# Seven products of halves in three more projections of a two-layer transformer kernel

## The chip, the cores and the metric

The kernel runs on one core of a Trainium2 chip, in float32 throughout. The metric is the time of one execution on the device in microseconds (us). Seven units of the core matter here: TensorE (PE, with its weight loads written PEld), VectorE (DVE), ScalarE (ACT), GpSimd (POOL), the DMA queue of SyncE (SP), the on-chip memory that the engines read and write (SBUF), and the accumulator banks that TensorE writes (PSUM, eight banks of 128x512 floats).

## The reference, cut to what matters

The input has 256 latent tokens and 256 context tokens, each of 1024 features. Two layers follow, each a mixer and a feed-forward part, then two further mixers with a dense and an expert feed-forward. Only these three matrix products are touched:

```
h @ w_in                  # first mixer ("proj0"): 512 tokens x 1024 x 3328 columns
concat(oa, ob) @ w_out    # first mixer's output ("wout0"): 512 x 1024 x 1024
h @ w_qkv                 # second mixer ("proj1"): of q | k | v, the 1024 key columns for 512 tokens
```

The first mixer's columns are attention queries and keys, then queries, two forget gates and an output gate of a gated recurrence, then values. Queries and keys of its attention go through an RMS norm and a rotation (in the kernel: "gqa").

## The kernel before, in words

**Units and the ring.** Activations lie transposed in SBUF, features on the 128 partitions: `H[:, k, t]` holds feature tile k (of 8) of token t, `X` the residual stream, `MIX` the mixer's output, `Y` scratch. Weights come as units of 1 MB (8 feature tiles x 256 columns) through `ring`, four slots in turn. The SP queue (L418) loads unit u when unit u-4 is done (semaphore `unit_done`), in the order of `STAGES` (L34). In the proj0 stage a unit of the first projection alternates with two units of the modulation weights: mod, proj0_j, mod, for j = 0 to 10. So the load of proj0_(j+1) waits for the first modulation unit of round j. Three more units of the projection (values) follow in another form (`tm_unit`).

**A plain unit** (`fm_unit`, L517) makes two tiles, each of 8 matmuls with 512 tokens as the moving side, 16 in all: `wout0` is four such units, the keys of `proj1` are four, `proj0` has 11. The modulation step of a round (`mod_step`, L513) is called after the first tile and after the unit. ScalarE copies the tiles out of PSUM (`copy_out`, L1128), with a Silu or Sigmoid for most of proj0; from round 3 on `gqa_step` (PE L713, ACT L1240) and VectorE's `gqa_prep` (L1590) norm and rotate queries and keys while later units run. For wout0 each half unit is taken by `take_tile` (L1132) as a square and a scaled copy; VectorE adds the squares (`sum_square`, L1481), and after the last tile TensorE makes the means (L476) and spreads them (L492) for `residual` (L1501).

**A unit of seven products** (`seven`, L559) is what `up0` and `swup` already do. The weights' four quarters (features x columns) and the activations' four quarters (features x tokens) are combined so that seven products of halves, each 4 matmuls with 256 tokens as the moving side, give what eight would. GpSimd makes four sums of weight quarters for each unit (`w_sums`, L2013: operations L2018, L2019, L2021, L2023); those of unit j+2 start when unit j is done. VectorE makes four sums of the activations once (`x_sums`, L1678), and four sums of the products for each unit (`c_sums`, L1692: L1700, L1703, L1705, L1708), the last of them after `unit_done`. ScalarE copies the first product out (L1162). TensorE waits for the weight sums (`sv_s`) after the second product. In the first unit of a stage the order differs: the sum products that need little of `x_sums` stand first.

**What stands around.** After the first attention comes the recurrence (`hgrn`): VectorE's `extend` (L1625, L1626, L1629, L1631), GpSimd's four copies (L2073), transposes (L777), and a norm whose last product `MIX` is what wout0 reads. After the modulated norm, `up0`.

Of the kernel before, what the change touches and what calls it, by code (L numbers as in the profile page):

```python
# [6 lines left out]
P = 128  # L7
# [23 lines left out]
SEVEN = ('up0', 'swup')  # L31
# [46 lines left out]
def build(nc, dram, out):  # L78
# [14 lines left out]
    with ctx:  # L93
# [172 lines left out]
        HALF_OF = {"wout0": 0, "wout1": 4, "twout0": 8, "twout1": 12}  # L266
# [9 lines left out]
        def mod_bank(n):  # L276

            return B[4 + 2 * (n % 2) if n < MOD_A else 4][:, 0:2 * P]
# [74 lines left out]
        def carried(d, h):  # L353
# [6 lines left out]
        WS = [[VT[:, i * 512:(i + 1) * 512].rearrange("p (k n) -> p k n", n=P) for i in range(4)],  # L360
              [b[:, i, :].rearrange("p (k n) -> p k n", n=P) for b in (PR, PTB) for i in range(2)]]

        def seven_at(name):

            return sum(units[s] for s in SEVEN[:SEVEN.index(name)])

        def x_quarter(b, s, n):

            return H[:, 4 * b:4 * b + 4, s * n:(s + 1) * n]
# [5 lines left out]
        def x_sum(i, n):  # L375

            return flat(MIX[:, 2 * i:2 * i + 2, :])[:, 0:4 * n].rearrange("p (k t) -> p k t", t=n)

        def c_parts(j, n):

            at = 6 * T * (j % 2)
            return flat(Y[:, :, :])[:, at:at + 6 * n].rearrange("p (i t) -> p i t", t=n)
# [83 lines left out]
        def _(pe):  # L466
# [5 lines left out]
            def norm(n, width, summed):  # L472
# [7 lines left out]
                if summed:  # L480
                    pe.wait_ge(S("norm_acc"), summed)
                    means(0, True, False)
                    pe.wait_ge(S(f"norm{n}_sq"), KT)
                    means(KT - 1, False, True).then_inc(S("norm_ms"), 1)
                else:
                    for k in range(KT):
                        pe.wait_ge(S(f"norm{n}_sq"), k + 1)
                        mm = means(k, k == 0, k == KT - 1)
                    mm.then_inc(S("norm_ms"), 1)
# [23 lines left out]
            def mod_step(n):  # L513

                mod_unit(n)
                if n > MOD_A:
                    mod_turn(n - 1)  # L517

# [17 lines left out]
            def tm_unit(u, tile, tts):  # L536

                w = unit(u).rearrange("p (k n) -> p k n", n=2 * P)
                for t in range(tts):
                    pe.wait_ge(lin_free, tile + t + 1)  # L540
                    for k in range(KT):
                        mm = pe.matmul(B[(tile + t) % 4][:, 0:2 * P], H[:, k, t * P:(t + 1) * P], w[:, k, :],  # L542
# [16 lines left out]
            def seven(name, width, ready):  # L559

                u0, n, per, o, x = base[name], width // 2, width // T, seven_at(name), 4 * SEVEN.index(name)

                def unit_of(j, it):
                    u, b0, sums = u0 + j, 4 * (j % 2), WS[j % 2]

                    def product(left, right, bank, half, wait=None):
                        for k in range(4):
                            if wait:
                                pe.wait_ge(S(wait[0]), wait[1] + wait[2] * k)
                            for lo, m in strips(n):  # L570
                                mm = pe.matmul(B[b0 + bank][lo:lo + m, half * n:(half + 1) * n], left[:, k, lo:lo + m], right[:, k, :],  # L571
                                               start=k == 0, stop=k == 3)
                        return mm

                    first = j == 0
                    unit(u, it)
                    if j >= 2:
                        pe.wait_ge(S("sv_c"), it * NSLOT + (o + j - 1))
                    product(w_quarter(u, 0, 0), x_quarter(0, 0, n), 0, 0, (ready, per, per) if first else None)\
                        .then_inc(S("sv_p1"), 1)  # L580
                    product(w_quarter(u, 0, 1), x_quarter(1, 0, n), 1, 0, (ready, 5 * per, per) if first else None)
                    pe.wait_ge(S("sv_s"), it * NSLOT + (o + j + 1))
                    if first:
                        product(sums[3], x_quarter(1, 1, n), 3, 0)
                        product(sums[0], x_sum(0, n), 2, 0, ("sv_x", x + 1, 0))
                    product(sums[1], x_sum(1, n), 1, 1, ("sv_x", x + 2, 0) if first else None).then_inc(S("sv_p"), 1)
                    if not first:
                        product(sums[0], x_sum(0, n), 2, 0)
                    product(sums[2], x_sum(2, n), 2, 1, ("sv_x", x + 3, 0) if first else None).then_inc(S("sv_p"), 1)
                    if not first:  # L590
                        product(sums[3], x_quarter(1, 1, n), 3, 0)
                    product(w_quarter(u, 1, 1), x_sum(3, n), 3, 1, ("sv_x", x + 4, 0) if first else None).then_inc(unit_done, 1)

                peel = FT % NSLOT
                for j in range(peel):
                    unit_of(j, 0)
                with pe.Fori(0, FT // NSLOT) as it:
                    for j in range(peel, peel + NSLOT):
                        unit_of(j, it)
# [113 lines left out]
            def gqa_step(i):  # L713

                if i < 6:
# [3 lines left out]
                    pe.matmul(B[6][:, 0:TC], mean_dh, MIX[:, i, :], start=True, stop=True).then_inc(S("gqa_ms"), 1)  # L719
# [311 lines left out]
            for j in range(11):  # L1031
                fm_unit(proj0_u(j), t0 + 2 * j, H, TC, ready=("norm0_out", 0, 2) if j == 0 else None, mod=MOD_A + 2 * j)
# [1219 lines left out]
```

## Time and profile before

| | us |
|---|---|
| median of three runs | 3529.87 (3523.51 to 3530.08) |
| the profiled execution | 3530.85 |
| its span | 3529.0 |
| TensorE busy | 3390.4 (96%) |
| TensorE weight loads | 2829.5 |
| VectorE busy | 804.8 |
| ScalarE busy | 690.1 |
| GpSimd busy | 323.7 |
| mean granted TensorE clock | 0.968 of full speed |

All times within the kernel are counted from the start of the span. An engine's busy time is the sum of its instructions; the chain of waits is followed back from the last instruction, and only work on it sets the end. A matmul in float32 stands in the rows as two instructions, so "x16" is 8 matmuls. A line of a timeline gives the start, the length of the merged group, the engine and source line, what is written and read, and in brackets how long the engine was idle before it and what released it.

### The profile page before, as it was taken

What the parts mean: (1) busy time and instruction counts of PE and PEld (TensorE: products, weight loads), DVE (VectorE), ACT (ScalarE), POOL (GpSimd) and SP (SyncE); (2) the same over time, 40 slices, a digit from 0 to 9 for tenths busy, and PEclk for the clock granted to TensorE, in tenths of its full rate; (3) what the DMA queues carried; (4) which work ended last, traced back from release to release, by engine and by line L of the source; (5) the groups of instructions that cost most, each with busy time, mean ns of one, the idle gap of its engine ahead of it and who ended that gap; (6) DMA issues with size and microseconds to landing.
All of it is one profiled execution on the core that took longest, in us unless ns stands there. A gap on an engine that the chain in (4) does not pass through costs nothing.

```text
span 3529.0 us, 79992 instructions
## 1 busy us (share of the span) xinstructions
PE 3390.4 (96%) x34474; PEld 2829.5 (80%) x34475; DVE 804.8 (23%) x1806; ACT 690.1 (20%) x1496; POOL 323.7 (9%) x317
## 2 busy tenths in 40 slices
PE   8999699999999999999999999989999999999998
PEld 4456658884557788787799887779999999988898
DVE  1114626650103321214232114220100010011000
ACT  2224122220113421212211112211111111101011
POOL 0000015540001010100075000000000000000000
PEclk9999689999899999999999999989999999999999
DMA  6446012222223244343344443339999999944476
GB/s 275 179 155 226 16 48 84 83 72 82 78 92 113 95 155 139 124 142 105 123 157 158 140 142 108 109 134 365 377 353 351 369 374 347 375 152 155 137 282 259
DMA packets 94771, 637.72 MB, mean 181 GB/s; under 512 B 10785, under 2 KB 11825, under 8 KB 38593
## 3 DMA queue, kind: packets, MB, share of 16 engines
q1 hardware_dynamic: 92048, 627.58, 48.8%
q0 software_dynamic: 2608, 8.49, 0.7%
q8 instruction: 87, 1.43, 0.2%
q14 instruction: 28, 0.22, 0.0%
HBM read 634.98 MB, written 1.05 MB: 180 GB/s over the span
## 4 chain that ended last, share of the span: by engine, by line
PE 94%; DVE 2%; ACT 2%; DMA 1%; issue 1%; SPq 0%; ACTq 0%; DVEq 0%
PE bank L949 20%; PE bank L528 20%; PE bank L621 19%; PE bank L571 11%; PE bank L642 5%; PE bank L542 4%; PE bank L909 2%; PE bank L476 2%; PE bank L502 1%; PE bank L678 1%; PE bank L964 1%; PE bank L660 1%; PE bank L667 1%; PE bank L1017 1%; DMA ring<-in_mod_a 1%
## 5 line engine op out<-in xcount | busy, mean ns | idle before, releaser
L621 PE MATMUL bank<-PROJ,ring 128*64 128x96 f32 (+2 forms) x7776 | 663.5, 282 | 1.0 <-ACT MIX L1466 0.4
L621 PEld LDWEIGHTS bank<-PROJ,ring 128*64 128x64 f32 (+1 forms) x7776 | 545.6, 147 | 116.9 <-issue 85.1
L528 PE MATMUL bank<-H,ring 128*128 128x256 f32 (+1 forms) x2336 | 620.6, 427 | 5.9 <-ACT H L1125 5.9
L528 PEld LDWEIGHTS bank<-H,ring 128*128 128x128 f32 x2336 | 445.1, 192 | 165.4 <-issue 111.3
L949 PE MATMUL bank<-MIX,ring 128*64 128x96 f32 x12544 | 524.1, 247 | 11.1 <-issue 10.9
L949 PEld LDWEIGHTS bank<-MIX,ring 128*64 128x64 f32 x12544 | 522.3, 138 | 13.3 <-issue 13.2
L949 PE MATMUL bank<-H,ring 128*128 128x256 f32 x896 | 193.7, 379 | 0.0
L949 PEld LDWEIGHTS bank<-H,ring 128*128 128x128 f32 x896 | 170.2, 190 | 23.4 <-issue 0.3
L642 PE MATMUL bank<-H,ring 128*128 128x256 f32 x768 | 177.7, 389 | 3.9 <-ACT PROJ L1196 3.7
L1876 DVE TENSOR_TENSOR PROJ<-SC,bank 128x96 f32 (+1 forms) x224 | 61.7, 275 | 483.4 <-ACT SC L1323 479.2
L642 PEld LDWEIGHTS bank<-H,ring 128*128 128x128 f32 x768 | 147.9, 195 | 28.0 <-issue 7.7
L542 PE MATMUL bank<-ring,H 128*128 128x256 f32 x704 | 158.7, 388 | 2.8 <-ACT PROJ L1130 1.7
L542 PEld LDWEIGHTS bank<-ring,H 128*128 128x128 f32 x704 | 136.4, 195 | 25.2 <-issue 6.1
L1323 ACT ACT_TABLE_LOAD x61 | 78.3, 1283 | 324.7 <-PE bank L949 302.1
L1323 ACT ACTIVATE SC<-bank 128x96 f32<-128x96 f32 (+1 forms) x224 | 59.8, 267 | 416.5 <-PE bank L949 415.9
L571 PE MATMUL bank<-H,ring 128*64 128x128 f32 (+1 forms) x1056 | 126.4, 315 | 3.7 <-ACT H L1125 2.8
L571 PEld LDWEIGHTS bank<-H,ring 128*64 128x64 f32 (+1 forms) x1056 | 107.9, 158 | 15.8 <-ACT H L1125 4.0
L1730 DVE SCALAR_TENSOR_TENSOR SC<-Y,par,SC 128x510 f32<-128x510 f32 x88 | 102.6, 1206 | 43.4 <-ACT SC L1170 40.4
L1484 DVE TENSOR_TENSOR H<-H 128x256 f32<-128x256 f32 (+1 forms) x48 | 29.0, 605 | 275.7 <-ACT H L1134 252.7
L571 PE MATMUL bank<-MIX,VT 128*64 128x128 f32 (+1 forms) x792 | 89.6, 308 | 0.0
L2004 DVE TENSOR_TENSOR X<-X,bank 128x512 f32<-128x512 f32 x28 | 19.2, 687 | 304.7 <-PE bank L1017 304.7
L909 PE MATMUL bank<-MIX,ring 128*128 128x256 f32 x384 | 83.4, 380 | 3.3 <-ACT MIX L1424 3.3
(318 smaller groups left out, 3138.2 us busy)
## 6 DMA issues: line engine op xcount, KB each, us to landing
ring<-in_moe_up SPq DMA_DIRECT2D x224, 1024.0 KB, 5.5
ring<-in_moe_down SPq DMA_DIRECT2D x128, 896.0 KB, 6.1
ring<-in_up SPq DMA_DIRECT2D x44, 1024.0 KB, 4.8
ring<-in_mod_b SPq DMA_DIRECT2D x40, 1024.0 KB, 5.5
ring<-in_tproj SPq DMA_DIRECT2D x32, 1024.0 KB, 4.8
ring<-in_proj SPq DMA_DIRECT2D x26, 1024.0 KB, 4.9
ring<-in_gates SPq DMA_DIRECT2D x24, 1024.0 KB, 4.8
ring<-in_down SPq DMA_DIRECT2D x32, 704.0 KB, 4.0
```

The lines of the kernel that those rows point to most:

```text
L476: mm = pe.matmul(B[7][:, c:c + 1], H[:, k, c * P:(c + 1) * P], mean_d[:, 0:1], start=first and c == 0, stop=last, skip_group_check=True)
L502: mm = pe.matmul(mod_bank(n)[lo:lo + 32, :], cs[:, k, :], w[:, k, :], start=k < 4, stop=k >= 4)
L528: mm = pe.matmul(B[(tile + t) % 4][:, 0:width], w[:, k, t * P:(t + 1) * P], src[:, k, 0:width], start=k == 0, stop=k == k_n - 1)
L542: mm = pe.matmul(B[(tile + t) % 4][:, 0:2 * P], H[:, k, t * P:(t + 1) * P], w[:, k, :], start=k == 0, stop=k == KT - 1)
L571: mm = pe.matmul(B[b0 + bank][lo:lo + m, half * n:(half + 1) * n], left[:, k, lo:lo + m], right[:, k, :], start=k == 0, stop=k == 3)
L621: mm = pe.matmul(B[bank][lo:lo + m, 0:width], w[:, k, lo:lo + m], src(s * half + k), start=s == 0 and k == 0, stop=s == 1 and k == half - 1)
L642: mm = pe.matmul(gate_bank(i)[:, 0:T], w[:, k, (i % 2) * P:(i % 2 + 1) * P], H[:, k, 0:T], start=k == 0, stop=k == KT - 1)
L909: mm = pe.matmul(B[tile % 4][:, 0:T], w[:, b, k, :], src(k), start=k == 0, stop=k == 3)
L949: mm = pe.matmul(B[(t0 + 2 * j + t) % 4][lo:lo + m, 0:n], w[:, k, t * P + lo:t * P + lo + m], src[:, k, 0:n], start=k == 0, stop=k == KT - 1)
L1323: act.activation(CONV[:, j % 2, 0, 0:width], src, ACT.Silu).then_inc(S("sw_s"), 1)
L1730: ins = dve.scalar_tensor_tensor(out=o, in0=u, scalar=col, in1=o, op0=ALU.mult, op1=ALU.add)
L1876: dve.tensor_tensor(PROJ[:, bass.ds(it * (NSLOT * width) + j * width, width)], g, up, ALU.mult)\
```

## The change

Three more stages take seven products in place of eight: the 11 feature-major units of proj0, the 4 of wout0, and the 4 key units of proj1. `seven` becomes `seven_unit`, called once for each unit, with the operands' places chosen by stage. Around it:

- In proj0 the modulation step stands between the third and fourth product (`between`), and a modulation step now does its small transposes (`mod_turn`) before its unit. Three PSUM banks turn among the units and a fourth holds the lone product, so a unit waits in its middle for the sums of the unit before it (`tight`).
- ScalarE's activations of proj0 read the summed tiles from SBUF, in place; `gqa_prep` is interleaved with `c_sums` on VectorE.
- GpSimd's first sum is written over a weight quarter in the ring; each sum now waits for the one before it. GpSimd also gets the sums for proj0 at the start, for wout0 beside the end of the recurrence, and those of up0's first two units after units 2 and 3 of wout0. Its two early bias loads wait for the end of proj0's unit 10.
- `c_sums` has five operations, the first of 256 columns, where it had four.
- In wout0 the tiles are taken after `c_sums` of their unit, and VectorE's adding of squares is put between the `c_sums`.

```diff
-SEVEN = ('up0', 'swup')
+SEVEN = ('proj0', 'wout0', 'up0', 'proj1', 'swup')
+SEVEN_UNITS = {'proj0': 11, 'wout0': 4, 'up0': 22, 'proj1': 4, 'swup': 22}
...
+            def seven_unit(name, j, it=0, ready=None, tight=False, between=None):
...
+                unit(u, it)
+                if q >= 2:
+                    pe.wait_ge(S("sv_c"), it * NSLOT + (q - 1))
+                if tight and q >= 1:
+                    pe.wait_ge(S("sv_c0"), q)
...
+                product(w_quarter(u, 0, 0), x_quarter(name, 0, 0), solo, 0, ...).then_inc(S("sv_p1"), 1)
+                product(w_quarter(u, 0, 1), x_quarter(name, 1, 0), pair[0], 0, ...)
+                pe.wait_ge(S("sv_s"), it * NSLOT + (q + 1))
+                if first:
+                    product(w_sum(u, q, 3), x_quarter(name, 1, 1), pair[2], 0)
+                    product(w_sum(u, q, 0), x_sum(name, 0), pair[1], 0, ("sv_x", x + 1, 0))
+                product(w_sum(u, q, 1), x_sum(name, 1), pair[0], 1, ...).then_inc(S("sv_p"), 1)
+                if between:
+                    between()
+                if tight and not first:
+                    pe.wait_ge(S("sv_c"), q)
...
-                fm_unit(proj0_u(j), t0 + 2 * j, H, TC, ready=("norm0_out", 0, 2) if j == 0 else None, mod=MOD_A + 2 * j)
+                seven_unit("proj0", j, ready="norm0_out" if j == 0 else None, tight=True, between=lambda: mod_step(MOD_A + 2 * j))
                 mod_step(MOD_A + 2 * j + 1)
...
-            wout("wout0", MIX, TC)
+            for j in range(4):
+                seven_unit("wout0", j)
...
-                fm_unit(u0 + 4 + j, t0 + 8 + 2 * j, H, TC)
+                seven_unit("proj1", j)
...
             for j in range(11):   # ScalarE
+                seven_head("proj0", j)
+                mod_row(MOD_A + 2 * j)
+                mod_row(MOD_A + 2 * j + 1)
+                seven_done("proj0", j)
...
+            x_sums("wout0")       # VectorE
+            for j in range(4):
+                c_sums("wout0", j)
+                for k in ((), (1,), (2, 3), (4, 5))[j]:
+                    sum_square(1, k, TC)
+            residual(1, TC, 5)
...
+                pool.tensor_tensor(s2, a11, a21, ALU.subtract).then_inc(S("sv_w"), 1)
+                pool.wait_ge(S("sv_w"), it * (3 * NSLOT) + (3 * q + 1))
+                pool.tensor_tensor(s0, a21, a22, ALU.add).then_inc(S("sv_w"), 1)
...
+            w_sums("proj0", 0)    # GpSimd
+            w_sums("proj0", 1)
+            for j in range(9):
+                sums_ahead("proj0", j)
...
-            pool.wait_ge(S("hg_mix"), 4)
-            w_sums("up0", 0, 0)
-            w_sums("up0", 1, 0)
+            pool.wait_ge(S("hg_dg"), 4)
+            w_sums("wout0", 0)
+            pool.wait_ge(S("hg_done"), B_HEADS)
+            w_sums("wout0", 1)
+            sums_ahead("wout0", 0)
+            sums_ahead("wout0", 1)
+            for j in range(2):
+                pool.wait_ge(unit_done, seven_u("wout0", 2 + j) + 1)
+                w_sums("up0", j)
```

## Rows read from the trace of the kernel before

**Rows 1.** The page: the chain that ended last, by engine.
```profile
PE 94%; DVE 2%; ACT 2%; DMA 1%; issue 1%; SPq 0%; ACTq 0%; DVEq 0%
```
**Rows 2.** Timeline of proj0, TensorE (start us, us): two tiles, a modulation step, then values.
```profile
65.20 7.11 PE L528 MATMUL bank<-H,ring 128*128 128x512 f32 x16
...
73.72 7.11 PE L528 MATMUL bank<-H,ring 128*128 128x512 f32 x16
...
243.18 14.06 PE L542 MATMUL bank<-ring,H 128*128 128x256 f32 x64
```
**Rows 3.** Timeline: wout0 on TensorE, and the means after it.
```profile
443.12 55.20 PE L528 MATMUL bank<-MIX,ring 128*128 128x512 f32 x128 [0.78 <-DVE MIX L1676]
...
498.15 1.90 PE L476 MATMUL bank<-cst,H 128*128 128x1 f32 x16
...
500.63 1.16 PE L492 MATMUL bank<-cst,stat 128*128 128x128 f32 x8 [0.57 <-DVE stat L1492]
501.82 1.29 DVE L1508 TENSOR_TENSOR Y<-Y,bank 128x512 f32<-128x512 f32 x2 [1.25 <-PE bank L492]
```
**Rows 4.** Timeline: copies of two key units of proj1 on ScalarE.
```profile
1014.00 1.09 ACT L1130 ACTIVATE PROJ<-bank 128x512 f32<-128x512 f32 x2 [13.07 <-PE bank L528]
1027.73 1.08 ACT L1130 ACTIVATE PROJ<-bank 128x512 f32<-128x512 f32 x2 [12.65 <-PE bank L528]
```
**Rows 5.** Timeline of up0: its units 0, 1 and 2 begin; a last sum.
```profile
522.88 4.54 PE L571 MATMUL bank<-H,ring 128*128 128x256 f32 x10 [2.00 <-ACT H L1125]
530.20 1.89 PE L571 MATMUL bank<-H,VT 128*128 128x256 f32 x8
538.84 3.62 PE L571 MATMUL bank<-H,ring 128*128 128x256 f32 x16
539.04 0.69 DVE L1708 TENSOR_TENSOR Y<-Y,bank 128x512 f32<-128x512 f32 x1 [0.59 <-PE bank L571]
550.92 3.62 PE L571 MATMUL bank<-H,ring 128*128 128x256 f32 x16
```
**Rows 6.** Timeline: proj0's first tile, and the first modulation unit.
```profile
45.70 10.04 PE L528 MATMUL bank<-H,ring 128*128 128x512 f32 x16 [2.00 <-ACT H L1125]
55.67 1.07 PE L502 MATMUL bank<-ring,MIX 128*32 128x256 f32 x16
```
**Rows 7.** A load of a unit on SP, and GpSimd's and VectorE's work beside wout0.
```profile
457.30 41.52 SPq L418 DMA_DIRECT2D ring<-in_up  x4
457.79 0.69 DVE L1484 TENSOR_TENSOR H<-H 128x512 f32<-128x512 f32 x1 [14.72 <-ACT H L1134]
462.19 1.26 POOL L2018 TENSOR_TENSOR VT<-ring 128x512 f32<-128x512 f32 x1 [48.89 <-DMA ring<-in_up]
464.63 1.27 POOL L2021 TENSOR_TENSOR VT<-VT,ring 128x512 f32<-128x512 f32 x1
464.72 1.73 DVE L1484 TENSOR_TENSOR H<-H 128x512 f32<-128x512 f32 x1 [6.24 <-ACT H L1134]
465.99 1.59 POOL L2023 TENSOR_TENSOR VT<-ring,VT 128x512 f32<-128x512 f32 x1
```
**Rows 8.** One microsecond: busy PE, PEld, DVE, ACT, POOL; granted clock, DMA share, GB/s.
```profile
949.00:950.00 1.00, 0.01 (x1) 0.01 (x1) 1.00 (x3) 0.63 (x1) 0.00 (x0) 0.66 0.56 225
```
**Rows 9.** The chain in order of time: means and their spreading, later.
```profile
504.42 13.83 PE bank L476 x64
...
518.81 2.09 PE bank L492 x8
```
**Rows 10.** Timeline: end of the recurrence.
```profile
409.20 4.09 POOL L2073 COPY SC<-SCB 32x512 f32<-32x512 f32 x4 [406.08 <-ACT SC L1255]
409.54 1.10 DVE L1626 TENSOR_TENSOR Y<-Y,PROJ 128x512 f32<-128x512 f32 x1
414.59 0.15 DVE L1631 TENSOR_TENSOR DEC<-PROJ 128x4 f32<-128x4 f32 x1
```
**Rows 11.** Timeline: reciprocal of a gqa step on VectorE.
```profile
136.76 3.35 DVE L1598 RECIPROCAL SC<-SC 128x512 f32<-128x512 f32 x1 [13.67 <-ACT SC L1249]
```

More of the change, by code:

```diff
@@ L28 @@
 MOD_A = 8
-SEVEN = ('up0', 'swup')
+SEVEN = ('proj0', 'wout0', 'up0', 'proj1', 'swup')
+SEVEN_UNITS = {'proj0': 11, 'wout0': 4, 'up0': 22, 'proj1': 4, 'swup': 22}
+SEVEN_WIDTH = {'proj0': 512, 'wout0': 512, 'up0': 512, 'proj1': 512, 'swup': 256}
 MOD_P = 22
@@ new lines, in seven_banks, with seven_parts @@
+        def seven_banks(name, j):
+            n = SEVEN_WIDTH[name] // 2
+            if name == "proj0":
+                return (0, 0) if j == 0 else (4, (j % 2) * n), [((3 * j + 1 + i) % 4, 0) for i in range(3)]
+            b0 = 4 * ((j + (name == "proj1")) % 2)
+            return (b0, 0), [(b0 + 1 + i, 0) for i in range(3)]
+        def seven_parts(name, j):
+            n, q = SEVEN_WIDTH[name] // 2, seven_at(name) + j
+            if name in ("up0", "swup"):
+                at = 6 * T * (q % 2)
+                c = flat(Y[:, :, :])[:, at:at + 6 * n].rearrange("p (i t) -> p i t", t=n)
+                return c[:, 0:4, :], c[:, 4:6, :]
+            d, e = {"proj0": (PROJ[:, 2 * j * TC:2 * (j + 1) * TC], SC[:, 2 * TC + (q % 2) * TC:2 * TC + (q % 2 + 1) * TC]),
+                    "wout0": (PROJ[:, (10 + 2 * (j % 4)) * TC:(12 + 2 * (j % 4)) * TC], PROJ[:, (8 + q % 2) * TC:(9 + q % 2) * TC]),
+                    "proj1": (flat(K1[:, 2 * (j % 4):2 * (j % 4) + 2, :]), SC[:, (q % 2) * TC:(q % 2 + 1) * TC])}[name]
+            return d.rearrange("p (i t) -> p i t", t=n), e.rearrange("p (i t) -> p i t", t=n)
@@ L557, in pairs @@
                         fm_unit(u0 + j, t0 + 2 * j, H, width, it, 2 * NSLOT)
[L559 to L592, printed above, removed]
@@ L1930, in _ @@
             modulate(0, TC)
-            gqa_prep()
+            x_sums("proj0", "norm0_out")
+            gqa_weight()
+            for j in range(11):
+                c_sums("proj0", j)
+                if 3 <= j < 10:
+                    gqa_prep(j - 3)
             attention(0)
@@ L1943, in _ @@
             modulate(4, TC)
+            x_sums("proj1", "norm4_out")
+            for j in range(4):
+                c_sums("proj1", j)
             attention(1)
@@ L2088, in _ @@
                     pool.wait_ge(S("merged"), KT)
-                    w_sums("swup", 0, 0)
-                    w_sums("swup", 1, 0)
-                    sums_ahead("swup")
+                    w_sums("swup", 0)
+                    w_sums("swup", 1)
+                    with pool.Fori(0, FT // NSLOT) as it:
+                        for j in range(NSLOT):
+                            sums_ahead("swup", j, it)
     return nc
```

291 lines of the change are left out of this document (173 added, 118 removed).

## The prediction

> **What bounds the kernel now.** I read the chain of waits by engine first: TensorE makes 94% of it [rows 1], so a matmul saved there is time saved, unless something takes its place at that spot. I then read the timeline of each stage that is changed. Proj0 is unbroken TensorE work: tiles start 8.52 us apart, a modulation step lying between them [rows 2]. wout0 runs from 443.12 to 498.15, that is 55.03 us or 13.76 per unit, and TensorE goes straight on to the means [rows 3]. The keys of proj1 take 13.73 per unit (1027.73 - 1014.00) [rows 4]. No engine but TensorE is on the path there. In up0, which already takes seven products, unit 1 starts at 538.84 and unit 2 at 550.92, 12.08 apart, also unbroken [rows 5]. So half-size products cost no extra weight-load time here, and the form works at its full worth of 7/8.
>
> **The gain.** A unit falls from 13.76 to 12.08, 1.68 less. Proj0: 11 x 1.68 = 18.5. wout0: 4 x 1.68 = 6.7. Keys: 4 x (13.73 - 12.08) = 6.6. Together 31.8. The modulation step (8.52 - 6.88 = 1.64) and the gqa step are moved, not shortened, and I take them as before.
>
> **First unit of proj0.** It waits for the normed activations, tile by tile. Before, the first tile and this wait take 55.67 - 45.70 = 9.97, 3.1 more than 6.88 [rows 6]. The first unit of up0, which waits for the same ScalarE work, takes 538.84 - 522.88 = 15.96, 3.9 more than 12.08 [rows 5]. Loss 0.8.
>
> **The ring and GpSimd in proj0.** The load of proj0_(j+1) is issued when the first modulation unit of round j is done. Call s the moment at which TensorE passes the wait for the weight sums. From s to that modulation unit's end are one product (12.08 / 7 = 1.73) and the step (1.64), 3.4 in all. Then the load: issued at 457.30, sums begun at 462.19, 4.9 [rows 7]. Then four sums on GpSimd: 462.19 to 465.99 + 1.59, 5.4, and 0.1 for the added wait, 5.5. So s to s is at least 13.8, and TensorE's own round is 12.08 + 2 x 1.64 = 15.4: hidden, by 1.6. If a sum takes longer that slack goes first. In round 0 it is not hidden: the modulation step comes after three products past s (5.2 + 1.6 = 6.8), so 17.2 against a natural 15.4. A stall of 1.8, with small waits 2.0, once. Proj0 nets 18.5 - 0.8 - 2.0 = 15.7.
>
> VectorE's reciprocal of 3.35 [rows 11] now stands before the product sums of the next unit, and ScalarE's activations before that; but TensorE asks for those sums only in the middle of the following unit (3 products and a step, 6.8 us in). I cost this at nothing; its cover is those 6.8 us and the rest of the round. The values after unit 10 wait for the last sums at their second tile, 1.64 and about 3.5 us in, against one operation of 0.69 [rows 5]: nothing. The bias loads moved behind unit 10 are first read in the second layer's attention: nothing. In proj1 the sums of activations lie beside the query units, and value units follow the last key unit in other banks: nothing is exposed, 6.6 stays.
>
> **up0 and swup.** One operation more on VectorE per unit and one more wait on GpSimd, 0.1 to 0.3 each, beside 12.08 of TensorE in up0: nothing. swup has half the columns, and with 5.4 + 0.1 of sums against half of 12.08, 6.0 per unit, it is still hidden. Bound 0 to 1 together; I take 0.
>
> **GpSimd beside VectorE.** A sum of squares on VectorE takes 0.69 alone, and 1.73 where it starts during a GpSimd sum: it ends 0.55 after that sum does, and GpSimd's next one is stretched to 1.59 [rows 7]. Operations of VectorE with one source in PSUM keep 0.69 beside GpSimd. The change puts GpSimd's sums at three new exposed places.
>
> (a) wout0's first sums begin when GpSimd's copies end, 409.20 + 4.09 = 413.3, beside the last extension of the recurrence, which ends at 414.59 + 0.15 [rows 10]. Beside the copies the same operation took 1.10. I reckon two blocked operations, ending near 416.5; TensorE wants them at 415.0. Cost 1.5 (0 to 2.5).
> (b) wout0_1's sums lie beside the recurrence's norm: one small reciprocal on the path, 0.7 (0 to 1).
>
> (c) **The end of wout0**, the largest. Let T be the end of the last matmul. Before, the means follow at once and VectorE goes on at 501.82, T + 3.6 [rows 3]. Now the last sum (T + 0.74) comes first, and then, in VectorE's order, the sums of squares 4, 5 and 6, since 4 and 5 stand behind the last `c_sums`. At T GpSimd starts the sums for up0_1. By the row of 1.73 each sum of squares waits for a GpSimd sum: they end near T + 2.0, 3.6 and 5.3. ScalarE's squares are ready by T + 3. TensorE then idles for 5.3 us. After down0, in a like gap, the granted clock falls in the microsecond from 949 to 950 (0.66, between the levels 1.00 and 0.50, which is 1.2 GHz) while TensorE stands idle (0.01 busy) [rows 8]. So I take the lower level: 8 matmuls of means at 13.83 / 32 = 0.43 are 3.5, the spreading 2.09 [rows 9] where it was 1.16. T + 5.3 + 3.5 + 0.55 + 2.1 = T + 11.45. Loss 7.9. At the upper clock it would be 5.2; with no blocking and the upper clock, 3.0 (0.74 and three of 0.69, with small waits). I take 7.9, nearest to the rows of the same operations, and keep 3.0 as the other end.
>
> The Trainium skill (SBUF — State Buffer, Who interferes with whom) says that whichever of the two engines issues first holds the shared port for its whole instruction, and that order, not shape, decides who blocks. By that rule, if VectorE kept the port between its operations, GpSimd would be the one to wait and the loss would be 3.0 and not 7.9; the row shows VectorE waiting, and this trace agrees with the rule where GpSimd was first.
>
> **Sum.** 31.8 - 0.8 - 2.0 - 1.5 - 0.7 - 7.9 = 18.9. The profiled execution took 3530.85, 1 above the median of 3529.87. 3530.85 - 18.9 = **3512**. In shares 0.5%. The measurement of this kernel can tell about 0.2% (7 us) from no change.
>
> **Rivals.**
> - *Milder joints.* VectorE gets the port first, or the clock holds, at the end of wout0; the recurrence hides (a) and (b); the losses are then 3.0 + 0.8 + 2.0: time 3530.85 - 31.8 + 5.8 = 3505, or 3503 if round 0 doesn't stall. For it: GpSimd and VectorE both start at T, within 0.2 us. Against it: VectorE's first operation there reads PSUM, so GpSimd has the port when the squares come. Chance 0.17.
> - *More lost.* The sums from PSUM and the activations from SBUF in place, the modulation's shared bank, or TensorE's clock falling after the stall of round 0 cost 4 to 11 more. Time 3516 to 3523. Chance 0.15.
> - *The ring decides proj0: slower than before.* If a load and its four sums take over 15.4 - 3.4 = 12.0 us, where I have 10.4, every round waits. GpSimd would have to be stretched, at each sum by what VectorE's work does to it (1.59 for 1.27 gives 6.7 for four: still under 12), and the write into the ring would have to cost as well. It decides from 7.1 us for four sums. To end 7 us above before, 26 us must be lost in 10 rounds, 2.6 each, so 9.7 us for four sums: time 3538. Nothing in the rows shows a sum above 1.6. Chance 0.04.
> - *It nets out.* Several of these together eat the gain down to within 7 us: 3524 to 3537. Chance 0.06.
> - That the change doesn't do what it says has no footing: the same products run in up0.
>
> **How the numbers follow.** Forecast 0.58, milder 0.17, more lost 0.15, netting out 0.06, slower 0.04. Predicted time 3512. The range takes in the milder case at 3503 and most of the case of more lost, to 3521. Faster by over 0.2% needs under 3523: 0.58 + 0.17 + 0.15 = 0.90, of which I leave 0.02 to the bound; same 0.07; slower 0.05 with rounding.
>
> **What would show each step.** In proj0 rounds without gqa start 15.4 apart, with idle time of TensorE only in unit 1 before its third product, about 2 us, released by GpSimd. wout0 and the keys show 12.1 per unit. Sums of squares after wout0 at 1.3 to 1.7 each, idle TensorE of 5 us, and a granted clock of 0.50 at the means. VectorE's `extend` ends later than 414.7 relative to its start by about 1.8. The prediction is wrong if TensorE idles in each round of proj0 with GpSimd or VectorE as its releaser, if a product of four takes over 1.73 there, or if the squares take 0.69 each.

## The result, and the profile after

The kernel after takes **3512.07 us** (median of 4 runs, 3507.52 to 3512.93). The kernel before took 3529.97 beside it (4 runs, 3523.51 to 3534.44). The ratio is 0.9949, with a 95% interval of 0.9936 to 0.9961. The profiled execution took 3511.37; its span is 3509.5 against 3529.0, and the mean granted clock 0.965 against 0.968. TensorE is busy 3358.9 us (3390.4 before) and GpSimd 432.5 (323.7). The page of the kernel after, the chain that ended last by engine (compare [rows 1]):

```profile
PE 93%; DVE 2%; ACT 2%; issue 2%; DMA 1%; POOL 0%; SPq 0%; DVEq 0%; ACTq 0%
```

GpSimd did a third more work and still rounds to 0% of the chain: its only pieces there are the four sums of 63.30 to 68.61, ahead of the one stall of proj0. What it costs elsewhere it costs through VectorE, as will be seen.

I read the change of time stage by stage: the same point of the program is looked up in both traces, and the difference of the two starts is how far the kernel after is ahead there.

| point | before | after | ahead |
|---|---|---|---|
| proj0 begins | 45.70 | 44.62 | 1.1 |
| values begin | 243.18 | 224.56 | 18.6 |
| wout0 begins | 443.12 | 428.55 | 14.6 |
| T, last matmul of wout0 ends | 498.15 | 477.20 | 20.95 |
| up0 begins | 522.88 | 509.77 | 13.1 |
| the piece x704 of the chain, after proj1 and its output projection | 1212.15 | 1192.14 | 20.0 |
| the stage after swup begins | 1918.60 | 1900.17 | 18.4 |
| experts' first products | 2360.28 | 2346.14 | 14.1 |
| end of the span | 3529.0 | 3509.5 | 19.5 |

**Proj0.** Timeline of TensorE in the kernel after: unit 1's third product, and the starts of units 2 and 3 (80.36 and 95.53):

```profile
68.66 1.99 PE L608 MATMUL bank<-PROJ,PR 128*128 128x256 f32 x8 [1.65 <-POOL PTB L2113]
...
80.36 3.72 PE L608 MATMUL bank<-H,ring 128*128 128x256 f32 x16
...
85.65 0.50 PE L544 MATMUL bank<-fst,MIX 128*128 128x2 f32 x4
86.08 1.07 PE L537 MATMUL bank<-ring,MIX 128*32 128x256 f32 x16
87.08 1.99 PE L608 MATMUL bank<-MIX,ring 128*128 128x256 f32 x8
...
95.53 2.64 PE L608 MATMUL bank<-H,ring 128*128 128x256 f32 x11
```

Units start 15.17 apart (95.53 - 80.36) and TensorE has no gap in them. The one stall is that of unit 1 in front of its third product, 1.65 us, released by GpSimd's last sum. A unit of 12.08 leaves 3.09 for two modulation steps, 1.54 each.

GpSimd in the same stretch:

```profile
77.92 1.27 POOL L2107 TENSOR_TENSOR VT<-ring 128x512 f32<-128x512 f32 x1 [9.32 <-DMA ring<-in_proj]
79.26 1.28 POOL L2109 TENSOR_TENSOR ring<-ring 128x512 f32<-128x512 f32 x1
80.62 1.27 POOL L2111 TENSOR_TENSOR VT<-ring 128x512 f32<-128x512 f32 x1
81.97 1.27 POOL L2113 TENSOR_TENSOR VT<-ring,VT 128x512 f32<-128x512 f32 x1
```

Four sums take 5.3 us, none is stretched, and their end at 83.24 is just ahead of the third product at 83.92. That is 0.7 of slack; this load took 5.9 us from its issue at 72.05 to the sums. The next took 4.9, and its sums end at 97.41, 1.7 ahead of 99.08.

**End of the recurrence.** Timeline of GpSimd and VectorE (compare [rows 10]):

```profile
397.57 1.10 DVE L1698 TENSOR_TENSOR Y<-Y,PROJ 128x512 f32<-128x512 f32 x1
398.21 1.58 POOL L2107 TENSOR_TENSOR PR<-ring 128x512 f32<-128x512 f32 x1
398.59 1.22 DVE L1701 TENSOR_TENSOR DEC<-PROJ 128x4 f32<-128x4 f32 x1
399.74 0.15 DVE L1703 TENSOR_TENSOR DEC<-PROJ 128x4 f32<-128x4 f32 x1
...
422.01 0.25 DVE L1745 RECIPROCAL stat<-stat 128x16 f32<-128x16 f32 x1 [1.82 <-ACT stat L1337]
```

The last operation L1701 on 128x4 elements took 1.22 us where the last one before had taken 0.15: it began while GpSimd's first sum of wout0 ran. (The 1.10 of L1698 ahead of it lies beside the end of GpSimd's copies, as in [rows 10].) The small reciprocal of the norm began during such a sum too (GpSimd's third ran from 420.91 to 422.17) and kept its 0.25. TensorE behind the extension:

```profile
402.06 5.34 PE L828 MATMUL bank<-VT,PROJ 128*128 128x128 f32 x32 [0.58 <-ACT PROJ L1326]
```

The same matmuls took 3.84 before. The granted clock is 0.50 here from 395 to 405, so it was low already ahead of the blocked operation.

**wout0 and its end.** wout0 runs from 428.55 to 477.20, 48.65 or 12.16 per unit ([rows 3]: 13.76). Behind it:

```profile
477.25 1.27 POOL L2107 TENSOR_TENSOR VT<-ring 128x512 f32<-128x512 f32 x1 [6.10 <-PE bank L608]
477.27 0.69 DVE L1783 TENSOR_TENSOR PROJ<-PROJ,bank 128x512 f32<-128x512 f32 x1 [2.31 <-PE bank L608]
477.88 4.53 DVE L1553 TENSOR_TENSOR H<-H 128x512 f32<-128x512 f32 x3
...
478.60 1.59 POOL L2109 TENSOR_TENSOR ring<-ring 128x512 f32<-128x512 f32 x1
...
482.46 3.58 PE L511 MATMUL bank<-cst,H 128*128 128x1 f32 x16 [5.29 <-DVE H L1553]
...
486.60 2.08 PE L527 MATMUL bank<-cst,stat 128*128 128x128 f32 x8 [0.57 <-DVE stat L1561]
488.71 1.29 DVE L1577 TENSOR_TENSOR Y<-Y,bank 128x512 f32<-128x512 f32 x2 [2.17 <-PE bank L527]
```

Three additions of squares took 4.53 us together, TensorE idled 5.29 us for them, and the means and their spreading then took 3.58 and 2.08 where [rows 3] has 1.90 and 1.16. The scaling by the norm begins at T + 11.5; before it began at T + 3.7. The granted clock in single microseconds (columns as in [rows 8]):

```profile
479.00:480.00 1.00, 0.00 (x0) 0.00 (x0) 0.96 (x2) 1.00 (x4) 1.00 (x1) 1.00 0.91 352
480.00:481.00 1.00, 0.00 (x0) 0.00 (x0) 0.97 (x2) 0.74 (x2) 0.92 (x2) 0.68 0.95 401
481.00:482.00 1.00, 0.00 (x0) 0.00 (x0) 1.00 (x1) 0.00 (x0) 0.92 (x2) 0.50 0.47 197
```

It falls from 1.00 to 0.50 (2.4 to 1.2 GHz) while TensorE stands idle, before the means begin.

**Keys and the experts' entry.** The chain in order of time has the four key units of proj1 in 48.35 us, against 4 x 13.73 = 54.9 by [rows 4], at a granted clock of 1.00:

```profile
987.12 48.35 PE bank L608 x224
```

The loss ahead of the experts is a different thing. TensorE at the first expert:

```profile
2342.59 0.63 PE L1022 MATMUL bank<-cst,Y 128*96 128x128 f32 x2 [7.03 <-issue]
2346.14 6.11 PE L994 MATMUL bank<-MIX,ring 128*64 128x96 f32 x87 [2.91 <-issue]
```

"Issue" is a wait for nothing that the profile shows as work. The kernel before has one such gap here, 6.06 us ahead of its L949; the kernel after has two, 9.94 together. The DMA view of the long gap (2335.6 to 2342.6), and the queue of the single packet from 2340 to 2344:

```profile
DMA packets 0, 0.00 MB, mean 0 GB/s; under 512 B 0, under 2 KB 0, under 8 KB 0
...
q8 instruction: 1, 0.02, 1.4%
```

So the long gap has no packet of any queue; the packet of the instruction queue starts at 2343.1, where the second gap begins.

### The profile page after: what moved, and what is told of

Read it like the earlier page. It is cut to its first block, busy times and chain, and to the rows that moved or that the text cites. A ratio compares the mean times of both kernels' runs of the same rounds, so it can differ in the third digit from the quotient of the medians.

```text
span 3509.5 us, 81384 instructions
## 1 busy us (share of the span) xinstructions
PE 3358.9 (96%) x34930; PEld 2919.0 (83%) x34931; DVE 868.3 (25%) x1957; ACT 692.6 (20%) x1501; POOL 432.5 (12%) x393
## 4 chain that ended last, share of the span: by engine, by line
PE 93%; DVE 2%; ACT 2%; issue 2%; DMA 1%; POOL 0%; SPq 0%; DVEq 0%; ACTq 0%
PE bank L994 20%; PE bank L666 18%; PE bank L608 18%; PE bank L563 12%; PE bank L687 5%; PE bank L579 5%; PE bank L954 2%; PE bank L511 2%; PE bank L537 1%; PE bank L723 1%; PE bank L1009 1%; PE bank L705 1%; PE bank L712 1%; PE bank L1062 1%; ACT H L1175 1%
## 5 line engine op out<-in xcount | busy, mean ns | idle before, releaser
L563 PE MATMUL bank<-H,ring 128*128 128x256 f32 x1856 | 408.1, 383 | 3.4 <-ACT H L1175 3.3
L563 PEld LDWEIGHTS bank<-H,ring 128*128 128x128 f32 x1856 | 354.9, 192 | 56.1 <-issue 4.7
L994 PE MATMUL bank<-H,ring 128*128 128x256 f32 x896 | 193.7, 379 | 0.0
L608 PE MATMUL bank<-H,ring 128*64 128x128 f32 (+1 forms) x1296 | 185.1, 331 | 5.5 <-ACT H L1175 4.8
L994 PEld LDWEIGHTS bank<-H,ring 128*128 128x128 f32 x896 | 170.2, 190 | 23.4 <-issue 0.3
L608 PE MATMUL bank<-MIX,ring 128*64 128x128 f32 (+1 forms) x1272 | 181.2, 321 | 0.8 <-DVE MIX L1748 0.8
L687 PE MATMUL bank<-H,ring 128*128 128x256 f32 x768 | 177.9, 389 | 3.9 <-ACT PROJ L1264 3.7
L608 PEld LDWEIGHTS bank<-H,ring 128*64 128x64 f32 (+1 forms) x1296 | 154.2, 165 | 28.6 <-ACT H L1175 7.2
L687 PEld LDWEIGHTS bank<-H,ring 128*128 128x128 f32 x768 | 147.9, 196 | 28.2 <-issue 7.7
L608 PEld LDWEIGHTS bank<-MIX,ring 128*64 128x64 f32 (+1 forms) x1272 | 147.6, 161 | 19.2 <-issue 4.1
L2107 POOL TENSOR_TENSOR PR<-ring 128x512 f32<-128x512 f32 x31 | 39.8, 1282 | 639.9 <-DMA ring<-in_swup 270.2
```

Source lines behind the costliest of these rows:

```text
L563: mm = pe.matmul(B[(tile + t) % 4][:, 0:width], w[:, k, t * P:(t + 1) * P], src[:, k, 0:width], start=k == 0, stop=k == k_n - 1)
L608: mm = pe.matmul(B[bank[0]][lo:lo + m, at:at + n], left[:, k, lo:lo + m], right[:, k, :], start=k == 0, stop=k == 3)
L687: mm = pe.matmul(gate_bank(i)[:, 0:T], w[:, k, (i % 2) * P:(i % 2 + 1) * P], H[:, k, 0:T], start=k == 0, stop=k == KT - 1)
L994: mm = pe.matmul(B[(t0 + 2 * j + t) % 4][lo:lo + m, 0:n], w[:, k, t * P + lo:t * P + lo + m], src[:, k, 0:n], start=k == 0, stop=k == KT - 1)
L2107: pool.tensor_tensor(s2, a11, a21, ALU.subtract).then_inc(S("sv_w"), 1)
```

## The experiments

T is the moment at which wout0's last matmul ends; VectorE's last sum of products begins 0.07 later. Each single run is judged by the stretch that it touches, since stretches that no edit touches differ by some microseconds from run to run (last part of this section).

**e1: GpSimd's sums out of the way of the squares.**

```diff
+                if j == 1:
+                    pool.wait_ge(S("norm_ms"), 3)
                 w_sums("up0", j)
```

> GpSimd's sums for up0's second unit start after the means of the next norm, so nothing of GpSimd runs beside the sums of squares at the end of wout0. From the last matmul of wout0 (T) to the first scaling of Y on VectorE it is 11.5 us in the changed kernel, 3.7 before. Theory (shared port and clock): the three sums of squares take 0.7 each instead of 1.2 to 1.65, TensorE starts the means at T + 3.0, and the stretch is 6.5 if the clock holds, 8.3 if it falls. Rival (the order of VectorE's work alone costs, GpSimd doesn't matter): squares as long as they are, stretch 11.5.

Measured: 3507.38, T = 476.45.

```profile
477.13 2.14 DVE L1553 TENSOR_TENSOR H<-H 128x512 f32<-128x512 f32 x3
...
479.32 3.23 PE L511 MATMUL bank<-cst,H 128*128 128x1 f32 x16 [2.90 <-DVE H L1553]
...
485.23 1.28 DVE L1577 TENSOR_TENSOR Y<-Y,bank 128x512 f32<-128x512 f32 x2 [2.17 <-PE bank L527]
```

The three operations take 0.71 each in place of 1.51, and the scaling begins at T + 8.8, 2.7 sooner; 2.4 of it is the shorter wait, 0.35 the means. The blocking by GpSimd is shown. The result is 0.5 beyond the 8.3 that the theory had for a lower clock. The granted clock stayed at 1.00 through the gap of 2.9 us and was 0.50 from 480 on, inside the means.

**e2: squares 4 and 5 ahead of the last sum of products.**

```diff
+                if j == 3:
+                    sum_square(1, 4, TC)
+                    sum_square(1, 5, TC)
                 c_sums("wout0", j)
-                for k in ((), (1,), (2, 3), (4, 5))[j]:
+                for k in ((), (1,), (2, 3), ())[j]:
```

> VectorE adds squares 4 and 5 before the product sums of wout0's last unit; GpSimd's work stays where it is. Theory: one sum of squares is left after T, blocked once, so TensorE starts the means at about T + 3.3 and VectorE scales Y at T + 6.8 to 8.6 (after: 11.5). Rival (the product sums are late because of the squares put ahead of them): T + 9 or more.

Measured: 3512.33; T = 478.04.

```profile
479.49 1.75 DVE L1553 TENSOR_TENSOR H<-H 128x512 f32<-128x512 f32 x1 [0.69 <-ACT H L1195]
...
481.30 2.70 PE L511 MATMUL bank<-cst,H 128*128 128x1 f32 x16 [3.30 <-DVE H L1553]
...
486.68 1.28 DVE L1577 TENSOR_TENSOR Y<-Y,bank 128x512 f32<-128x512 f32 x2 [2.17 <-PE bank L527]
```

The scaling begins at T + 8.6. One addition is left behind T and it is blocked (1.75 us). That is the theory's result, at the edge of its range. The total did not fall: the run was 0.8 later already at the start of wout0, and from up0 to the end, where nothing was edited, it lost 3.0 on the kernel after. The end of wout0 itself repeats well where nothing there is edited: T + 11.5 in the kernel after, e5, e7 and e9.

**e3: both edits.**

> Both repairs at the end of the first output projection: the sums of squares 4 and 5 stand ahead of the last sum of products, and GpSimd's second weight sums of the next stage wait for the norm's means. Theory (blocked squares and the lower clock are two terms): T is the end of the last matmul; the two squares are done before T or at T + 0.7, the third at T + 2 at the latest, unblocked (0.7), the scaling by the norm starts at T + 5.5 to 7.0, against T + 11.5 in the changed kernel and T + 8.8 and T + 8.65 with one repair each. Rival (the repairs act on the same term and don't add): T + 8.5 or later.

Measured: 3508.65, T = 477.75.

```profile
479.20 0.69 DVE L1553 TENSOR_TENSOR H<-H 128x512 f32<-128x512 f32 x1 [0.70 <-ACT H L1195]
...
479.95 1.95 PE L511 MATMUL bank<-cst,H 128*128 128x1 f32 x16 [2.24 <-DVE H L1553]
...
482.46 2.08 PE L527 MATMUL bank<-cst,stat 128*128 128x128 f32 x8 [0.57 <-DVE stat L1561]
```

The scaling begins at 484.57, T + 6.8: 4.7 of the 7.8 us are back. The means run at the upper clock now, but the spreading still at the lower (2.08). This too varies: e10, with the same edits here, had the means at 2.75 behind the same gap of 2.24, and its scaling at T + 7.6.

**e4: TensorE kept at work across the gap.** 12 matmuls of 256 columns go into an unused bank, behind wout0 (a row of x24, 5.34 us); their result is not read.

```diff
+            pe.wait_ge(S("sv_c"), 14)
+            for _ in range(12):
+                pe.matmul(B[0][:, 0:T], ident, C("cos", T), start=True, stop=True)
             norm(1, TC, 2)
```

> Twelve matmuls of 256 columns that compute nothing needed go to TensorE right after wout0, about 5.2 us, into a free bank; nothing else is changed. Theory (the clock is part of the loss): the means start at T + 5.3 as before and take 1.8 instead of 3.6, the spreading 1.2 instead of 2.1, VectorE scales Y at T + 8.8. Rival (the clock doesn't matter there or falls all the same): T + 11.5, or later by what the extra matmuls take.

Measured: 3506.51, T = 475.49.

```profile
476.17 4.55 DVE L1556 TENSOR_TENSOR H<-H 128x512 f32<-128x512 f32 x3
...
480.77 1.95 PE L511 MATMUL bank<-cst,H 128*128 128x1 f32 x16
...
483.29 1.16 PE L527 MATMUL bank<-cst,stat 128*128 128x128 f32 x8 [0.57 <-DVE stat L1564]
484.48 1.28 DVE L1580 TENSOR_TENSOR Y<-Y,bank 128x512 f32<-128x512 f32 x2 [1.25 <-PE bank L527]
```

The squares are blocked exactly as in the kernel after (4.55), and means and spreading take 1.95 and 1.16. The scaling begins at T + 9.0, 2.5 sooner. So of the 7.8 us, 2.5 is the clock alone.

**e8: wout0 left at eight products.** With them its sums on VectorE and GpSimd are gone, and GpSimd's sums for up0 stand again where they were before; all else is as in the kernel after. The edit is cut here.

```diff
-SEVEN = ('proj0', 'wout0', 'up0', 'proj1', 'swup')
+SEVEN = ('proj0', 'up0', 'proj1', 'swup')
...
-            for j in range(4):
-                seven_unit("wout0", j)
+            wout("wout0", MIX, TC)
```

> wout0 goes back to four plain units with sixteen matmuls each, with GpSimd's sums for up0 where they were; proj0 and the keys of proj1 stay with seven products. Theory (what wout0 gains on TensorE, 6.4, is lost again at its end, 7.8, and in the recurrence before it, about 2): 3508 to 3511 us, that is as fast or up to 4 us faster than the changed kernel at 3512. Rival (each stage gives its eighth): 3512 + 6.4 = 3518.5.

Measured: 3506.52 (5 runs, 3505.18 to 3509.81), ratio 0.9932 [0.9918, 0.9946]. That is 1.5 below the theory's range and 12 below the rival, in which each stage gives its eighth: seven products in wout0 gained nothing here. That they cost time is likely, not certain, as the two ratios' intervals overlap: from the values to up0's body (the chain's piece x1218) this kernel takes 289.4 us and the kernel after 291.9, 2.5 more, which is hardly more than this stretch varies. Of the margin of 5.5 between the medians the rest lies elsewhere: at the experts' entry this kernel waits 2.4 + 3.4 us against 7.0 + 2.9.

**e9: GpSimd's first sums of wout0 wait for the recurrence's last extension.**

```diff
             pool.wait_ge(S("hg_dg"), 4)
+            pool.wait_ge(S("hg_x"), 8 * B_HEADS - B_HEADS)
             w_sums("wout0", 0)
```

> GpSimd begins the first weight sums of the output projection only when the recurrence's last extension is done. Theory (the shared stretch there blocked VectorE): the last extension takes 0.15 us instead of 1.22, TensorE's wait after it is 1.0 to 1.2 us shorter and the tail from there to the output projection 1.1 to 2.4 us shorter; GpSimd's sums end about 1.5 us later and still ahead of TensorE. Time 3509.6 to 3511. Rival (VectorE was late for another reason): the extension still takes 1.1 or more and nothing is saved.

Measured: 3514.09; wout0 begins at 426.56, 2.0 sooner than in the kernel after.

```profile
396.94 1.09 DVE L1698 TENSOR_TENSOR Y<-Y,PROJ 128x512 f32<-128x512 f32 x1
397.96 0.15 DVE L1701 TENSOR_TENSOR DEC<-PROJ 128x4 f32<-128x4 f32 x1
398.03 0.15 DVE L1703 TENSOR_TENSOR DEC<-PROJ 128x4 f32<-128x4 f32 x1
```

L1701 takes 0.15 again. It does so in every kernel in which GpSimd doesn't sum here (e8 to e12); in after, e1, e2, e3, e5, e6 and e7 it has 1.22, and in e4, whose copies ended later, 0.58. The mechanism is shown, and its price: from the first transposes of the extension to L828 it is 8.90 us in the kernel after and 7.83 here (7.84 before), so 1.1. The stretch from the values to wout0 is 1.8 shorter, but that is within what it varies without an edit (e4 began wout0 at 426.84): L828 took 3.84 here and in e11 and e12, 5.3 to 5.5 in after, e1, e4 and e10, and 6.2 to 6.4 in e2, e3, e5, e7 and e8, with an operation blocked or without. The total missed the theory's 3509.6 to 3511: from up0's body to the end, where nothing is edited, this run lost 4.8 on the kernel after.

**e7: products before transposes in the modulation steps of attention.**

```diff
+                if n >= MOD_A + MOD_P:
+                    mod_unit(n)
+                    mod_turn(n - 1)
+                    return
                 if n > MOD_A:
                     mod_turn(n - 1)
                 mod_unit(n)
```

> In the first layer's attention each modulation step runs its products before the transposes again, as in the kernel before; in the first projection the new order stays. Theory (the 1.5 us that attention lost come from that order): the attention steps are 0.06 to 0.07 us shorter each, 18 of them, so from the values' start to the end of attention 1.1 to 1.6 us less, time 3510.5 to 3511. Rival (they come from something else, for instance the other bank or the buffers): within 0.3 us of the changed kernel there.

Measured: 3519.99. The same tile of attention, first in the kernel after and then in e7:

```profile
268.84 1.13 PE L705 MATMUL bank<-PROJ 64*128 64x512 f32 x4 [0.97 <-ACT VT L1191]
...
329.95 0.70 PE L705 MATMUL bank<-PROJ 64*128 64x256 f32 x4
```

```profile
269.00 1.13 PE L709 MATMUL bank<-PROJ 64*128 64x512 f32 x4 [0.97 <-ACT VT L1195]
...
328.71 0.70 PE L709 MATMUL bank<-PROJ 64*128 64x256 f32 x4
...
397.12 1.76 DVE L1702 TENSOR_TENSOR Y<-Y,PROJ 128x512 f32<-128x512 f32 x1
398.80 1.22 DVE L1705 TENSOR_TENSOR DEC<-PROJ 128x4 f32<-128x4 f32 x1
```

61.11 us against 59.71: the order costs attention 1.4 us, as expected. (The kernel before has the old order as well, and takes 1.4 less than the kernel after from the values to this point.) But the gain was gone at wout0 (429.71). GpSimd's sums now came before VectorE's last extension by more, and blocked two of its operations in place of one (1.76 and 1.22, where the kernel after has 1.10 and 1.22), which cost 1.1 more up to the matmuls behind it (9.97 against 8.90); the rest of what was lost there is spread, L828's own 6.29 for 5.34 above all. The total missed the theory's 3510.5 to 3511 by 9. Most of that lies after up0, in unedited stretches: 7.4 us, of which 3.0 are waits for the experts' loads (4.0 us, where the kernel after waited 1.0).

**e5: the modulation step ahead of TensorE's wait for the weight sums, in proj0.**

```diff
+                if between:
+                    between()
                 pe.wait_ge(S("sv_s"), it * NSLOT + (q + 1))
...
-                if between:
-                    between()
```

> In the first projection the modulation step stands ahead of TensorE's wait for the weight sums instead of three products behind it. Theory (load and four sums are hidden by 1.6 us in every round, and exposed once because the step of round 0 came late): the stall of 1.99 us in unit 1 becomes 0 to 0.4, rounds stay 15.1 to 15.3 us apart, the stage from 44.6 ends at 222.6 to 223.2 instead of 224.6, time 1 to 2 us less than 3512. Rival (a round is held by load and sums, so the place of the step matters in every round): unit starts move from 15.17 apart to something else, by 0.5 us or more.

Measured: 3511.25. The stall of unit 1 is gone, the steps in units 2 and 3 are 15.17 apart as before (L544 at 82.21 and 97.37), and the values begin at 222.92 in the chain against 224.63, 1.7 sooner. So in the change the load of unit 1 was issued too late by the 1.65 us of the stall, about one product, once, and no other round was held. The total is 0.8 less, just short of the theory's 1 to 2.

**e6: two more operations of the same shape on GpSimd in each unit of proj0.** They repeat its first sum, into the same place.

```diff
+                if name == "proj0":
+                    for _ in range(2):
+                        step(pool.tensor_tensor(s2, a11, a21, ALU.subtract))
```

> GpSimd does two operations of the same shape more per unit of the first projection, so that its weight sums take six operations, about 8.0 us instead of 5.3. Theory (loop of load 4.9 to 5.9, sums, product and step 3.3 against TensorE's own round of 15.2; hidden by 1.6): the loop becomes 16.5 or more, rounds 16.2 to 17.0 us apart instead of 15.17, released by GpSimd, unit 1 stalls 4.7 us, the stage is 12 to 20 us longer, time 3524 to 3532. Rival (the cover is much longer than 1.6, for instance because the load comes early): only unit 1 stalls more, plus 2.7 us, time 3514 to 3516.

Measured: 3522.89; the values begin 11.7 us later than in the kernel after. TensorE's waits for GpSimd in proj0:

```profile
71.54 3.78 PE L608 MATMUL bank<-PROJ,PR 128*128 128x256 f32 x8 [4.34 <-POOL PTB L2116]
...
91.57 1.99 PE L608 MATMUL bank<-PROJ,VT 128*128 128x256 f32 x8 [1.91 <-POOL VT L2116]
...
107.94 1.99 PE L608 MATMUL bank<-PROJ,PR 128*128 128x256 f32 x8 [0.94 <-POOL PTB L2116]
```

The rounds that have no gqa step are now 17.34 and 16.37 us long (L544 at 84.50, 101.84 and 118.21), where they were 15.17; those with a gqa step were 16.45 already and mostly cover the longer loop. So the loop of load, sums, product and step is about 16.4 with 2.7 us added, 13.7 without: the cover of the kernel after is about 1.5 us, as reckoned. The total is just under the theory's range, because most of the rounds have the longer cover. In the first stall the granted clock also fell, to 0.67 in the microsecond from 70 and 0.50 up to 77: the product behind it took 3.78 for 1.99.

**e10, e11, e12: the repairs together.** e10 has e1, e2, e5, e7 and e9 in one kernel; e11 adds the matmuls of e4; e12 is e8 with e5 and e7.

> All repairs in the changed kernel: both at the end of the output projection, GpSimd's wait for the recurrence's last extension, the modulation step ahead of the wait in the first projection, and the products before the transposes in attention. Theory (the terms are separate and add): 3512.1 - 1.7 (stall) - 1.8 (extension) - 1.2 (attention, which now isn't given back) - 5.5 (end of output projection) = 3502, between 3500 and 3504, so faster than the version with a plain output projection (3506.5). Rival (what one repair gains the next place takes back): 3506 to 3509.

> As the kernel with all repairs, and 12 matmuls of 256 columns into an unused bank keep TensorE at work across the wait for the last squares. Theory (after the repairs the means and the spreading still run at the lower clock for 2 us): 1 to 2.5 us less than with all repairs alone. Rival (the gap is now short enough for the clock to stay up without them): the same within 0.5 us or slower by the filler's own time.

> The kernel with the output projection as in before (eight products), with the modulation step ahead of the wait in the first projection and the products before the transposes in attention. Theory (both small terms are worth what their stages showed, 1.7 and 1.2 to 1.4, and without GpSimd's sums at the recurrence nothing takes them back): 3506.5 - 3.0 = 3503.5, between 3502 and 3505. Rival (the recurrence, which VectorE and ScalarE set, takes back the attention's gain): 3504.5 to 3505.5.

| kernel | time, 6 runs | ratio to before | values to up0's body | up0's body to experts | waits at the experts' entry |
|---|---|---|---|---|---|
| before | 3529.71 (11 runs) | | 286.35 | 1830.6 | 6.1 |
| after | 3512.07 (4 runs) | 0.9949 | 291.93 | 1829.6 | 7.0 + 2.9 |
| e10 | 3504.87 (3501.45 to 3507.75) | 0.9933 [0.9920, 0.9945] | 284.51 | 1831.6 | 6.9 + 4.6 |
| e11 | 3504.18 (3501.02 to 3505.93) | 0.9930 [0.9917, 0.9943] | 285.73 | 1830.7 | 3.4 + 4.7 |
| e12 | 3503.11 (3498.55 to 3504.32) | 0.9927 [0.9914, 0.9940] | 286.04 | 1825.9 | 2.3 + 4.9 |

(e3 and e10 to e12 ran on one chip, e1, e2 and e4 to e9 on another; each ratio is to the kernel before beside it.) e10's 3504.87 lies between the theory's range (3500 to 3504) and the rival's (3506 to 3509). It gains 7.4 us in the stretch that it edits, of 8.5 expected: the scaling begins at T + 7.6, not at T + 6. It is 1.5 shorter there than e12; but L828 alone took 5.34 in e10 and 3.84 in e12, and by more than that the stretch varies, so whether the form of seven products, with its repairs, is worth having in wout0 isn't shown. As a whole e12 is no slower: it takes back 5.7 between up0's body and the experts, 4.3 of it in the two waits at the experts' entry. The filler of e11 is no gain: with the repairs the squares are ready before it ends, and the scaling begins at T + 8.6 in place of T + 7.6. Its rival was right there. e12 came out at its theory; its runs all lie below those of the kernel after and of before. Between e10, e11 and e12 the intervals overlap, and I don't call one of them the fastest.

**What varies without an edit.** From up0's body to the experts, where no run has an edit, the kernels with seven products in wout0 took 1825.4 (e4) to 1832.5 (e7), and the start of wout0 lay between 426.84 and 429.39 in e1 to e4, which don't touch what is ahead of it. From the values to the end of attention, on the other hand, all kernels with the same order there agree within 0.1. That is why no total of a single run is argued from above.

## Why the prediction was right, and where it was not

The time came out as forecast (3512.07 for 3512.0) and most terms with it. That the median agrees to 0.1 us is luck: the four runs span 5 us, and several misses of 1 to 4 us cancelled.

- **The gain.** Units of 12.08: proj0's rounds are 15.17, wout0 12.16 per unit (6.4 saved, 6.7 forecast), the keys 6.6 saved, and up0 (263.15) and swup (136.3) as long as before. Right.
- **First unit and round 0.** Forecast a loss of 0.8 and a stall of 2.0. The stall was 1.65, and e5 shows its cause to be the one given. The first unit lost about 1.0: units 0 and 1 start 18.66 apart, 3.5 more than a round, where it was 2.5 before. Proj0 as a whole saved 17.5, not 15.7, and began 1.1 sooner. The step that failed is "The modulation step (8.52 - 6.88 = 1.64) and the gqa step are moved, not shortened": the modulation step takes 1.54 in place of 1.64, about 2 us over the 22 of the stage. It now has its transposes first, and stands between other products; which of the two shortens it no run separates. Why proj0 began sooner was not tried. (The gqa step stayed as it was: rounds with it are 1.28 longer after, 1.29 before.)
- **The ring in proj0.** Forecast a loop of 13.8 under a round of 15.4. No later round waited, and e6 puts the loop at about 13.7. Right, and the rival in which the ring decides proj0 falls.
- **Attention**, which had no term, lost 1.4: the new order of the modulation step costs that there (e7), whatever it does in proj0. The place where an order is moved has to be costed in every stage that calls it.
- **(a) Beside the extension.** The mechanism is right, the count was not: the sums blocked one operation in place of two, and that cost 1.1 (e9), not 1.5. The tail from the extension to the norm lost 2.6 in all, since the clock also came back later (L828 took 5.34 for 3.84); 1.2 came back at the norm, where the clock had been low before. Neither is shown to come from the blocking: the clock was 0.50 ahead of it already, and e8, with nothing blocked, had L828 at 6.30.
- **(b) The reciprocal** cost nothing (forecast 0.7). The "one small reciprocal on the path" was taken as blocked with no row of such an operation beside GpSimd; it kept its 0.25.
- **(c) The end of wout0.** Forecast T + 11.45 with blocked squares, the clock and the spreading; measured T + 11.5. Taken apart: clock 2.5 (e4), blocking 2.7 (e1), the order of VectorE's work 2.9 (e2), the last two together 4.7 (e3). They overlap: the two squares that e2 takes from behind T were blocked ones, and the clock fell at different points of the means, which took 3.58, 3.23, 2.70 and 1.95 in after, e1, e2 and e3. The rival of milder joints falls with it. The Trainium skill (SBUF — State Buffer, Who interferes with whom) has the engine that issues first hold the port; the trace agrees, with GpSimd's sum begun at 477.25 and the squares, the ones held, at 477.88.
- **What the sum hid.** wout0's part of the change saves 6.4 and costs 7.8 at its end and 1.1 beside the recurrence: a loss of 2.5, as much as e8's stretch says. The prediction had all these terms (6.7 against 1.5 + 0.7 + 7.9) and didn't say that this part alone is not worth making.
- **Experts' entry**, costed at nothing by leaving it out, lost 4.3 (577.97 us from swup's body to the first expert's products before, 582.28 after). From the last expert's first products to the end 3.5 us came back, by the clock: those products took 75.79 before and 74.14 after (granted clock 0.64 and 1.00 in their first 3 us), and the last means (x32) 6.55 and 4.41. These two misses nearly cancel, and that is luck: no edit touches the end, and with seven products in wout0 the last means took 6.61 in e9 and 3.94 in e2. The Trainium skill (Runtime: NRT & Kernel Launch, Instruction fetch mechanics) says that a taken branch to code outside of the loaded window waits for a DMA of that code. The trace agrees for the second gap, of 2.91 us, at whose start the packet of the instruction queue begins (2343.1). It shows no packet at all in the first and longer one, of 7.03. No kernel was run that moves that code alone, so what makes the first gap, and what sets its length, stays open.

## What to carry to other kernels

Where GpSimd and VectorE can hold each other up, ask of each added operation not only whether its engine has time, but what short operation on the critical path of the other engine starts beside it: 5 us of GpSimd's sums were covered in all rounds but one of proj0 and cost 2.7 us at the end of wout0, and a wait for one semaphore moved them away. Put the sums on which a norm waits ahead of the last product's sum. Put work that frees a buffer for the next load ahead of a wait that it doesn't need. And price each part of a change by itself: a sum that is right as a whole can hold a part that loses.

## What was not expected of the hardware

- Two small operations of VectorE beside GpSimd's sums behaved differently: a TENSOR_TENSOR on 128x4 elements with both sources in SBUF was held (1.22 us for 0.15), a RECIPROCAL on 128x16 with one source was not (0.25). A sum with one source in PSUM was not held either (L1783, 0.69). So a small size alone doesn't protect an operation; the number of sources in SBUF may decide, which these rows suggest and no run isolates.
- GpSimd is stretched as well: 1.59 for 1.27 when it alternates with VectorE's additions of squares, and 1.58 beside the last extension. In proj0 none of its sums was.
- TensorE waited at the experts' entry 5.4 to 7.0 us ahead of L1022 in nine kernels with seven products in wout0, 3.4 in both kernels with the filler and 2.3 or 2.4 in both with a plain wout0, though no edit is within 1800 us of it. The kernels with like code agree, which suggests that it goes with the code and not with the run; no kernel was profiled twice to show it.
- The granted clock fell to 0.50 in a stall of 4.3 us in proj0 (e6) and stayed at 1.00 through one of 1.65 (after).
